# Every second w_down block copied in memory to bf16 and read so twice

### What is the reference?

```python
D_MODEL = 2048
D_FF = 11 * D_MODEL // 4          # 5632
FFN_CONV = 3

def conv_ffn(h, conv_state, w_up, conv_w, conv_b, w_down):
    up = h @ w_up
    up, new_conv = causal_depthwise_conv(up, conv_state, conv_w, conv_b)
    g, u = jnp.split(up, 2, axis=-1)
    return (jax.nn.gelu(g, approximate=True) * u) @ w_down, new_conv

def decoder_layer(x, ssm_state, ssm_conv_state, ffn_conv_state, p):
    ...
    x = x + rms_norm(mix, p["norm_mix_post"])
    f, new_ffn_conv = conv_ffn(rms_norm(x, p["norm_ffn_pre"]), ffn_conv_state,
                               p["ffn_w_up"], p["ffn_conv_w"], p["ffn_conv_b"], p["ffn_w_down"])
    x = x + rms_norm(f, p["norm_ffn_post"])
    return x, new_ssm, new_ssm_conv, new_ffn_conv, chunk_v
```

### Which lines change?

During the up projection, in steps 2, 5, 8, ... 47, GpSimd issues a DMA that copies one odd block of `w_down` from memory to memory, float32 to bf16: 16 copies. Both down projections load the odd blocks from that copy and the even ones from the float32 weights. The output rows of A, two for each of eight steps, are spread over nine steps, and GpSimd's part of a row comes one step later than the vector engine's.

```diff
@@ weight_order
     for g in ("A", "B"):
-        out += [("w_down", b, 2816) for b in range(32)]
+        out += [("w_down", b, 2816) if b % 2 == 0 else ("w_db", b // 2, 2816) for b in range(32)]
     return out
@@ emit
+    din["w_db"] = nc.dram_tensor("w_db", [16, 128, 2816], BF16, kind="Internal").ap()
...
+    db_out = sig("db_out")
@@ dve_down
-            if g == "B" and 3 <= f < 11:
-                dve_yn(v, "A", 2 * (f - 3))
-                dve_yn(v, "A", 2 * (f - 3) + 1)
+            if g == "B":
+                for r in YA_ROWS.get(f, ()):
+                    dve_yn(v, "A", r)
@@ pool_load
             w, idx, n = WORD[j]
+            if w == "w_db":
+                pl.wait_ge(db_out.h, db_out.of("all"))
@@ pool_up
             pool_state(pl, t)
+            if t in DB_T:
+                b = DB_T.index(t)
+                pl.dma_start(out=din["w_db"][b, :, :], in_=din["w_down"][2 * b + 1, :, :]
+                             ).then_inc(db_out.h, db_out.dma("all"))
             if t in CV_T:
                 pool_cv(pl, CV_T.index(t))
 
     CV_T = (24, 28, 32, 36)
+    DB_T = range(2, 50, 3)
+    YA_ROWS = {f: range(16 * (f - 3) // 9, 16 * (f - 2) // 9) for f in range(3, 12)}
@@ gpsimd_prog, stage "d"
                     pool_load(pl, 2)
-                    if g == "B" and 3 <= f < 11:
-                        pool_y(pl, "A", 2 * (f - 3))
-                        pool_y(pl, "A", 2 * (f - 3) + 1)
+                    if g == "B":
+                        for r in YA_ROWS.get(f - 1, ()):
+                            pool_y(pl, "A", r)
```

### What did one profiled run look like?

How to read it: one execution, slowest core, us unless ns; L and a number is a source line. 1 busy time by engine, 2 the same in 40 slices (tenths; PEclk the granted TensorE clock), 3 DMA queues, 4 the chain that set the end, 5 groups by cost and what they waited for, 6 DMA issues and landing times.

```text
span 2492.1 us, 44740 instructions; the slowest of 8 cores (2465.2 to 2492.1 us)
## 1 busy us (share of the span) xinstructions
PE 2294.8 (92%) x15985; PEld 1483.0 (60%) x15985; DVE 1366.3 (55%) x2733; ACT 868.9 (35%) x1592; POOL 676.8 (27%) x753
## 2 busy tenths in 40 slices
PE   5888998889998898887999999999999999999994
PEld 4467886558445565545767545555555666446763
DVE  4668534774235734875421496888888885000113
ACT  3665643542226533553121343333333332111111
POOL 1336522550002823551100140222221210010223
PEclk8999999999999999998989999999999999999997
DMA  9785788935996975855659899766655895987996
GB/s 218 129 169 106 129 164 130 123 90 136 189 157 128 193 138 96 128 128 186 171 104 182 167 194 187 158 159 161 161 140 123 188 185 119 176 153 131 174 197 159
DMA packets 83338, 381.55 MB, mean 153 GB/s; under 512 B 9904, under 2 KB 18352, under 8 KB 58032
## 3 DMA queue, kind: packets, MB, share of 16 engines
q0 software_dynamic: 43952, 283.27, 63.8%
q1 hardware_dynamic: 34560, 78.63, 10.9%
q10 hardware_dynamic: 4608, 16.78, 1.8%
HBM read 576.88 MB, written 59.85 MB: 256 GB/s over the span
## 4 chain that ended last, share of the span: by engine, by line
PE 70%; DVE 11%; DMA 7%; issue 5%; ACT 4%; POOL 1%; DVEq 0%; SPq 0%; ACTq 0%; POOLq 0%
PE psum L978 23%; PE psum L922 10%; PE psum L1001 9%; PE psum L491 6%; PE psum L860 5%; PE psum L623 5%; PE psum L683 4%; DMA t_x1r<-x_A 2%; DMA t_wslot<-w_down 2%; DVE t_caccb L1655 1%; DMA x_B<-t_mo 1%; DVE t_cacc L1663 1%; PE psum L1021 1%; DVE t_mix L1885 1%; DVE t_fa L2100 1%
## 5 line engine op out<-in xcount | busy, mean ns | idle before, releaser
L978 PE MATMUL psum<-t_h,t_wslot 128*128 128x324 bf16 (+2 forms) x4224 | 695.8, 326 | 3.4 <-DVE t_fa L2111 2.7
L978 PEld LDWEIGHTS psum<-t_h,t_wslot 128*128 128x128 bf16 x4224 | 409.9, 97 | 288.8 <-issue 4.5
L1001 PE MATMUL psum<-t_actT,t_wslot 128*128 128x321 bf16 (+1 forms) x1936 | 323.8, 329 | 8.0 <-DMA t_wslot<-w_down 6.3
L1496 ACT ACTIVATE t_fa<-psum,t_cpk 128x510 f32<-128x510 f32 (+2 forms) x264 | 175.5, 671 | 416.8 <-PE psum L978 285.2
L1001 PEld LDWEIGHTS psum<-t_actT,t_wslot 128*128 128x128 bf16 x1936 | 188.3, 97 | 143.9 <-issue 12.7
L922 PE MATMUL psum<-t_mix,t_wslot 128*128 128x321 bf16 (+1 forms) x1536 | 258.3, 331 | 5.1 <-ACT t_accw L1445 3.1
L922 PEld LDWEIGHTS psum<-t_mix,t_wslot 128*128 128x128 bf16 x1536 | 151.5, 99 | 110.3 <-issue 7.7
L2167 DVE TENSOR_TENSOR t_accf<-t_accf,t_sqf 128x510 f32<-128x510 f32 (+2 forms) x32 | 23.7, 741 | 325.7 <-ACT t_sqf L1524 325.7
L2100 DVE SCALAR_TENSOR_TENSOR t_fa<-psum,t_cpk,t_fa 128x510 f32<-128x510 f32 (+2 forms) x264 | 150.3, 569 | 75.2 <-ACT t_fa L1496 74.0
L2287 POOL TENSOR_TENSOR t_cacc<-t_cacc,t_caccb 128x512 f32<-128x512 f32 (+2 forms) x88 | 117.0, 1331 | 221.0 <-DVE t_caccb L1655 120.8
L2111 DVE SCALAR_TENSOR_TENSOR t_fa<-psum,t_cpk,t_fa 128x510 f32<-128x510 f32 (+2 forms) x264 | 150.3, 569 | 19.0 <-DVE t_fa L2100 0.9
(11 more groups left out here) (315 smaller groups left out, 3626.5 us busy)
## 6 DMA issues: line engine op xcount, KB each, us to landing
t_wslot<-w_up POOLq DMA_DIRECT2D x62, 1024.0 KB, 11.3
t_wslot<-w_in POOLq DMA_DIRECT2D x60, 1024.0 KB, 10.1
t_wslot<-w_down POOLq DMA_DIRECT2D x64, 704.0 KB, 8.6
t_wslot<-w_out POOLq DMA_DIRECT2D x32, 1024.0 KB, 11.5
t_wslot<-w_v POOLq DMA_DIRECT2D x16, 1024.0 KB, 10.0
t_wslot<-w_ub POOLq DMA_DIRECT2D x16, 1024.0 KB, 6.1
t_sj<-sstT POOLq DMA_DIRECT2D x32, 512.0 KB, 10.6
o_sst_s<-t_sj ACTq DMA_DIRECT2D x32, 512.0 KB, 6.5
```

What stands on the lines that cost most here:

```text
L978: o = pe.matmul(bk[:, 0:n], W[:, kk * 128:(kk + 1) * 128], h[:, k, c0:c0 + n], start=(k == 0), stop=(k == 15))
L1001: o = pe.matmul(bk[ck][:, 0:n], W[:, k * 128:(k + 1) * 128], actT[g][:, kk, c0:c0 + n], start=(kk == 0), stop=(kk == 43))
L1496: a.activation(fa[q][z][:, o0:o0 + w], pb("fconv", g, c, z, ck)[:, 2:2 + w], AF.Identity, bias=fcw[:, ch, 3:4], scale=fcw[:, ch, 2:3]).the ...
```

### What were the times without the change?

| what | value |
|---|---|
| median of 3 runs (lowest, highest) | 2492.08 us (2491.72, 2493.51) |
| the profiled execution's own time | 2493.61 us |
| its span on the slowest core (core 7) | 2492.1 us |
| spans of the eight cores | 2465.2 to 2492.1 us |
| PE busy, share of the span | 2294.8 us, 92% |
| up projection, A alone / A and B / B alone | about 1392 to 1519 / 1519 to 1944 / 1944 to 2101 us |
| down projection A / B | about 2101 to 2261 / 2262 to 2469 us |
| DMA share, 1420 to 1540 / 1650 to 1950 / 2150 to 2250 / 2350 to 2400 us | 1.00 to 1.03 / 0.57 to 0.70 / 0.87 to 0.92 / 1.02 |
| granted TensorE clock, 2112 to 2125 / 2125 to 2150 / 2150 to 2250 us | 0.98 / 0.94 / 1.00 |

### What was predicted before the run?

The prediction took TensorE to bound both projections where the change acts. From 2492 us it took off 9 us for the down projections and added 13 us for the copies: 2496 us, range 2480 to 2511 us.

### Faster or slower?

Slower: a run takes 1.7% more time than it did.

| what | before | after |
|---|---|---|
| median | 2494.28 us (6 runs, with those beside the changed kernel) | 2538.63 us (6 runs) |
| ratio of the undisturbed runs | | 1.0172 (95% interval 1.0158 to 1.0186) |
| span of the profiled execution, slowest core | 2492.1 us (core 7) | 2534.5 us (core 5) |

The kernel is 1.72% slower, about 43 us; the forecast was 2496 us, at most 2511.

The account below looks back on a forecast made before the run.

Parts of the forecast that it names:

- The gain of the down projections: Down projections of A and B: shorter waits for weights, about 3 of 6.3 and 5 of 6.2 us, with the clock about 9 us.
- The work of a copy: DMA engines: a copy that writes 0.72 MB costs them about 4.2 us, at 5.8 us per MB.
- Of 25 us I expect about 13 to reach it: Steps of A alone: six copies add 25 us of DMA work, about 13 reach TensorE, the rest drains in slack.
- fall where the DMA share is 0.6 to 0.97 and loads have slack: Ten of the 16 copies, outside the steps of A alone: loads have slack there; the sum charges nothing for them.
- The rival forecast, 2484 us: Copies flow beside loads, wait for x_B grows 1 or 2 us, down-projection gain stands; chance 0.34 for faster by over 0.2%.

### Why was the prediction wrong?

**The main cause of the 43 us.** The bf16 copies of `w_down` blocks were issued where other transfers had a deadline and no room. Six of the 16 stood in the 6.9 us steps of the up projection that work group A alone and cost 38.4 us there; two stood in the 9 us steps of B alone, beside the stream of the recurrent states, and cost 14.7 us. The down projections became 7.2 us shorter. The same 16 copies, all issued in the 16 us steps that work A and B, gave 2484.87 us, a ratio of 0.9954 to the kernel before; with the six early ones put back it was 1.0107, with the two late ones put back 1.0005, with the whole change 1.0172. With the copies made but left unread it was 1.0217, so their reading is not the cause.

**The gain of the down projections: about right.** The prediction took 6.3 + 6.2 us of waits for down weights as what there is to win, and expected 9 us with the clock. With the change the waits were 2.8 + 2.5 us and the two down projections 7.2 us shorter. With all copies in the middle the whole kernel gained 0.46%, about 11 us (7 to 16 by its interval).

**The moved output rows of A** were in every kernel with copies and were not run by themselves. With the rows moved and the copies unread the down projections took 160.6 + 208.5 us, against 160.4 + 207.4 us before, so the moved rows account neither for the loss nor for the gain.

**The work of a copy: about right.** It was priced at 4.2 us of the DMA engines. Across 300 us of the middle steps the DMA share rose from 0.63 to 0.74 with seven copies, 33 / 7 = 4.7 us each. Where copies stood closer it was more: 0.63 to 0.97 with 13 copies in 300 us, about 7.8 us each.

**"Of 25 us I expect about 13 to reach it": this term failed.** 38.4 us reached TensorE up to step 20. The place and the chain were the ones forecast, loads of `w_up` and then the store of `x_B` that the vector engine waits for, but the sum let half of the 25 us of added DMA work drain in slack, although the prediction itself called the slack small and the backlog ahead of the store paid almost in full. There was no such slack: loads of `w_up` landed after 25.8 us instead of 13.6, with 20.7 us at hand, and TensorE waited 14.3 us for them; the wait behind the store grew by 15.7 us, to 18.4. These 30.0 us are more than all of the 25 us, so even the full charge would have fallen short; whether a copy was dearer here or the order of the transfers cost something was not separated. On another chip, with only the first four of the six copies left early (steps 2, 5, 8 and 11), TensorE waited 16.5 us for `w_up` and 7.3 us behind the store. With only the last two left early (steps 14 and 17) it did not wait for `w_up` and waited 17.9 us behind the store; how much of that was that chip's own stays open, as by its ratio of 0.9986 the kernel lost only 8 us against all copies in the middle.

**The clock after each new wait was left out of this term.** The granted clock was 0.83 to 0.85 from 1460 to 1500 us and 0.68 from 1580 to 1600 us, where it was 1.00 before the change. After the waits of 6.88 and 5.88 us, 64 matmuls took 16.15 and 16.68 us instead of 13.97; after the 18.38 us, 80 took 15.06 instead of 12.39. That is 2.2 + 2.7 + 2.7 = 7.6 us. With the 14.3 and 15.7 us it makes 37.6 of the 38.4 us that the stretch up to step 20 grew by.

**Ten copies "fall where the DMA share is 0.6 to 0.97 and loads have slack", at no cost: this failed for two of the ten.** The copies of steps 44 and 47 cost 14.7 us, about 10 in waits and the rest at a lower clock (0.95 over 2000 to 2100 us). The loads of weights did have slack, 13.1 us to landing with steps of 9 us and three of them in hand. The stream of states had none, and the prediction does not name it: with these two copies put back alone and the other 14 in the middle, TensorE waited up to 5.8 us for a state that had gone through store, load and scaling, the up projection from step 20 on took the same 548.1 us (533.4 before), and the ratio rose by 0.0051, 13 us.

**The measured sum.** With the measured terms it is 2492.1 - 7.2 + 38.4 + 14.7 = 2538.0 us; the span was 2534.5 us, mainly because on its slowest core the up projection began 4.2 us earlier than on the slowest core before.

**The rival forecast, 2484 us, needed the copies to flow beside the loads.** A time like that, 2484.87 us, was measured only with all copies moved to the steps of 16 us.

### What carries over to other kernels?

A DMA that nobody waits for still has a price, paid by the next transfer that someone does wait for, also in another queue. Put it where the steps are long beside the time a load takes to land, not evenly over the stage, and check every stream there with its own deadline, not the weights alone. When TensorE is the one that waits in the end, add the slower clock after each long wait to the wait itself: here 2.2 to 2.7 us after waits of 5.9 to 18.4 us, 1.1 us after one of 4.2 us, and nothing after one of 2.7 us.

### What did the runs show of the hardware that was not expected?

A full DMA share did not tell whether there was room. At 0.97 over 300 us of the middle steps TensorE waited for nothing, at about 1.0 in the steps of A alone six more copies cost 38 us. The share also rose faster than the work: 13 copies in 300 us took it from 0.63 to 0.97, about 7.8 us each, more than the 4.7 us each that seven of them had shown; the cause of that was not tried. What told the two places apart was time to landing against time to use: a `w_up` load took 17.5 us in the middle with all copies (9.2 without), with three steps of 16 us at hand, and 25.8 us in the steps of A alone, with three of 6.9 us. The Trainium skill, "Perfetto Trace Analysis", section "Identifying the Most-Contended Engine", says that the occupancy of the 16 DMA engines misleads and that one should go by how far the bandwidth of the memory is used. The trace agrees with the first by the two shares above. The second cannot be read off the profile's GB/s here (184 in the middle with all copies, 167 in the steps of A with the whole change), since they count a block as it lands, in bf16. An estimate from the same rows, with float32 read at twice the landed bytes and the writing of the copies added, gives about 315 GB/s in the middle with all copies, 325 in the steps of A before the change and 340 there with it: in the order of the harm, but close together.
